# A two-layer trunk on one core: bias rows, masks and some weights issued behind the first modulation, glu halves moved per group, query sums and index scores five channel tiles later

### What does this kernel compute?

```python
cond = silu(c)
for layer in range(2):
    shift, scale, gate = split(cond @ w_ada[layer] + b_ada[layer], 3)
    h = rms_norm(x, norm_g[layer]) * (1.0 + scale) + shift
    (qkv_a, z_a, beta, alpha, glu_in, z_b, q_c, k_c, v_c, z_c, q_i, k_i, w_i, gates) = split_columns(h @ w_in[layer])
    y_a = gated_delta_rule(silu(conv4(qkv_a)), beta, alpha) ... * silu(z_a)
    a_half, b_half = split(glu_in, 2)
    u = conv31(a_half * sigmoid(b_half), conv_b_w[layer]) + conv_b_b[layer]
    y_b = silu(layer_norm(u)) * silu(z_b)
    # top 64 keys per query by score = sum_h w_i * relu(q_i @ k_i); logits get a bias by relative position
    y_c = sparse_attention(rms_norm(q_c), rms_norm(k_c), v_c, q_i, k_i, w_i, rel_bias) * silu(z_c)
    merged = g_a * (y_a @ w_proj_a) + g_b * (y_b @ w_proj_b) + g_c * (y_c @ w_proj_c)
    x = x + gate * (merged @ w_out[layer])
```

### Which lines change?

The masks (`con` beyond its first 256 columns), the eight bias rows and the last quarter's weight chunks 18 to 21 are issued on SyncE's queue behind all `w_ada` loads of the first modulation. The bias rows have eight buffers and one semaphore. In layer 0 ScalarE makes the high part of the last quarter's activations after one cast rather than four, and moves each glu group as soon as it is complete, the second half into a buffer of its own (`glt1`). In both layers the turning of `misc` and the query sums stand ahead of channel tile 6 rather than 1, and the first index scores ahead of tile 9 rather than 4.

```diff
--- before.py
+++ after.py
@@ -61,7 +61,7 @@
 HC = P * HK * GW
 RING = 4
 SPLITS = 4 * RING
-STAGES = 6
+STAGES = 8
 G_IN = KT // HK
 G_PR = CT // HK
 GROUPS = 2 + 1 + 1 + 4 + 6 + 2 + 2 + 2 + 12 + 12 + 4
@@ -213,6 +213,7 @@
         mrow = sb("mrow", 205, [T])
 
         glt = sb("glt", 162, [4, T])
+        glt1 = sb("glt1", 166, [4, T])
         cacc = sb("cacc", 192, [4, T])
         ctan = sb("ctan", 196, [4, T])
         zs = [sb("zs0", 187, [CT, T]), sb("zs1", 195, [CT, T])]
@@ -248,7 +249,7 @@
         rst = sb("rst", 146, [T])
         hotsb = sb("hotsb", 114, [2 * T])
         rbb = sb("rbb", 116, [4, P])
-        stage = sb("stage", 118, [STAGES, 2 * T])
+        stage = [sb("stage0", 118, [6, 2 * T]), sb("stage1", 94, [2, 2 * T])]
 
         ps = nc.alloc_psum_tensor("ps", [P, 8, 512], F32)
         pb = [ps[:, 4 + n, :] for n in range(4)]
@@ -341,9 +342,13 @@
         @block.sync
         def _(sp):
             sp.dma_start(craw[:], cvec).then_inc(sem("c_landed"), 16)
-            sp.dma_start(con[:], consts).then_inc(sem("con_landed"), 16)
+            sp.dma_start(con[:, 0:2 * P], consts[:, 0:2 * P]).then_inc(sem("con_landed"), 16)
             sp.dma_start(hotsb[0:BUCKETS, :], hot).then_inc(sem("hot_landed"), 16)
             sp.dma_start(rbt[0:BUCKETS, :], rel_bias).then_inc(sem("rb_landed"), 16)
+
+            def masks_load():
+
+                sp.dma_start(con[:, 2 * P:], consts[:, 2 * P:]).then_inc(sem("masks_landed"), 16)
 
             def ada_load(n):
 
@@ -405,10 +410,14 @@
                     for n in range(32):
                         ada_load(n)
                         for i, at in ((5, 10), (4, 9), (3, 7), (2, 6), (1, 4), (0, 2)):
-                            if n >= at and (n - at) % 8 == 0:
+                            if n >= at and (n - at) % 8 == 0 and n - at < 24:
                                 chunk(6 * ((n - at) // 8) + i)
-                    chunk(22)
-                    chunk(23)
+                    for i in range(18, 24):
+                        chunk(i)
+                    masks_load()
+                    sp.wait_ge(sem("bias_row"), HEADS)
+                    for h in range(HEADS):
+                        sp.dma_start(skew[h], stage[h // 6][:, h % 6, :]).then_inc(sem("skew_stored"), 16)
                     hc += 24
                     group(wi, second + GW, hc)
                     hc += G_IN
@@ -439,8 +448,7 @@
                             sp.wait_ge(sem("w_used"), h0 - 4 * G_IN + RING)
                         else:
 
-                            for n in range(STAGES):
-                                sp.wait_ge(sem(f"skew{n}"), 16 * len(range(n, HEADS, STAGES)))
+                            sp.wait_ge(sem("skew_stored"), 16 * HEADS)
                         for qb in range(2):
                             keys = P * (qb + 1)
                             src = bass.AP(tensor=skew.tensor, offset=skew.offset + (T - 1 if qb == 0 else P - 1),
@@ -563,11 +571,7 @@
                 act.wait_ge(sem("bias_mm"), h + 1)
                 if h + 4 < HEADS:
                     bias_row(h + 4)
-                if h >= STAGES:
-                    act.wait_ge(sem(f"skew{h % STAGES}"), 16 * (h // STAGES))
-                A.copy(stage[:, h % STAGES, :], ps[:, h % 4, :]).then_inc(sem("bias_row"), 1)
-                act.wait_ge(sem("bias_row"), h + 1)
-                act.dma_start(skew[h], stage[:, h % STAGES, :]).then_inc(sem(f"skew{h % STAGES}"), 16)
+                A.copy(stage[h // 6][:, h % 6, :], ps[:, h % 4, :]).then_inc(sem("bias_row"), 1)
             act.wait_ge(sem("x_landed"), 16)
             act.wait_ge(sem("eps_ready"), 1)
             for q in range(4):
@@ -596,21 +600,25 @@
                     last.then_inc(sem("hh_ready"), 1)
 
                 if layer == 0:
-                    for q in range(4):
+                    for q in range(3):
                         rounds(hc, RING, hc % RING)
                         h_high(q)
                         rounds(hc + RING, 2, (hc + RING) % RING)
                         hc += 6
-                    rounds(hc, RING)
-                    hc += RING
+                    rounds(hc, 1, hc % RING)
+                    h_high(3)
+                    rounds(hc + 1, 5, (hc + 1) % RING)
+                    hc += 6
                     act.wait_ge(sem("w_used"), hc)
                     A.copy(glt[:], pairv(0)).then_inc(gemm_free[0], 1)
+                    rounds(hc, 2)
+                    act.wait_ge(sem("w_used"), hc + 2)
                     tanh_half(pairv(1), pairv(1)).then_inc(sem("glt_ready"), 1)
-                    rounds(hc, 2)
-                    act.wait_ge(sem("glt_free"), 2)
-                    A.copy(glt[:], pairv(2)).then_inc(sem("glu_moved"), 1)
-                    rounds(hc + 2, G_IN - 2, 2)
-                    hc += G_IN
+                    rounds(hc + 2, 2, 2)
+                    act.wait_ge(sem("w_used"), hc + RING)
+                    A.copy(glt1[:], pairv(2)).then_inc(sem("glu_moved"), 1)
+                    rounds(hc + RING, G_IN)
+                    hc += RING + G_IN
                     act.wait_ge(sem("w_used"), hc)
                     tanh_half(pairv(3), pairv(3)).then_inc(sem("glt_ready"), 1)
                 else:
@@ -1096,6 +1104,7 @@
                     if qb == 0:
 
                         pe.wait_ge(sem("g_ready"), L1)
+                        pe.wait_ge(sem("masks_landed"), 16)
                         for n, m in enumerate(("tri", "blk")):
                             M.matmul(pb[0][:, P + n * 16:P + n * 16 + 16], c_(m),
                                      gdec[:].rearrange("p a h -> p (a h)"), start=True, stop=True)
@@ -1136,7 +1145,7 @@
                                       start=True, stop=True)
                     mm.then_inc(sem("norm_ss"), 1)
 
-                inside = {0: {1: [turn_misc, qk_sums], 4: [lambda: index_scores(0)]}, 2: {4: [lambda: turn_probs(0)]},
+                inside = {0: {6: [turn_misc, qk_sums], 9: [lambda: index_scores(0)]}, 2: {4: [lambda: turn_probs(0)]},
                           6: {10: [lambda: turn_probs(1)]},
                           7: {4 * m + 2: [lambda m=m: norm_sums(m)] for m in range(4)}}
                 for n in range(8):
@@ -1536,7 +1545,8 @@
 
                     dve.wait_ge(sem("glt_ready"), 2 * layer + i + 1)
                     pair = 3 if layer == 0 and i else 1
-                    u = V.scalar_tensor_tensor(upad[:, 4 * i:4 * i + 4, pad:], pairv(pair), 1.0, glt[:], ALU.add,
+                    half = glt1 if pair == 3 else glt
+                    u = V.scalar_tensor_tensor(upad[:, 4 * i:4 * i + 4, pad:], pairv(pair), 1.0, half[:], ALU.add,
                                                ALU.mult)
                     if pair == 1:
                         u.then_inc(gemm_free[1], 1)
@@ -1846,6 +1856,7 @@
                                                nsq[m % 2][:], ALU.mult, ALU.mult).then_inc(sem("normed"), 1)
 
                 z_silu(0, 0, zsc)
+                dve.wait_ge(sem("masks_landed"), 16)
                 norm_qk(0, 1)
                 V.drain()
                 prep_inputs(0)
```

### Where does the old version spend its time?

How to read it: one execution, slowest core, us unless ns; L and a number is a source line. 1 busy time by engine, 2 the same in 40 slices (tenths; PEclk the granted TensorE clock), 3 DMA queues, 4 the chain that set the end, 5 groups by cost and what they waited for, 6 DMA issues and landing times.

```text
span 2304.5 us, 40201 instructions
## 1 busy us (share of the span) xinstructions
PE 2231.1 (97%) x16352; PEld 2016.2 (87%) x16352; DVE 1160.9 (50%) x1690; ACT 960.2 (42%) x1050; POOL 1659.6 (72%) x676
## 2 busy tenths in 40 slices
PE   5789999999999999999989999999999999999999
PEld 3789999987779988888989999998777899888899
DVE  5849984845444453543532884675545335421110
ACT  3234454472332544344334344437433254444442
POOL 1458778765555798998867886876655559988876
PEclk8889999999999999999999999999999999999999
DMA  9967645544443589898966674654444348976654
GB/s 372 387 215 227 175 137 175 157 146 136 132 126 108 190 326 332 284 346 322 337 217 179 196 211 134 175 166 144 141 128 134 117 119 308 344 228 189 208 202 156
DMA packets 228842, 479.68 MB, mean 208 GB/s; under 512 B 22080, under 2 KB 26304, under 8 KB 220128
## 3 DMA queue, kind: packets, MB, share of 16 engines
q1 hardware_dynamic: 227392, 475.50, 63.9%
q10 hardware_dynamic: 1312, 2.23, 0.3%
HBM read 471.25 MB, written 6.29 MB: 207 GB/s over the span
## 4 chain that ended last, share of the span: by engine, by line
POOL 49%; issue 36%; PE 15%; POOLq 1%; DVE 0%; ACT 0%; DVEq 0%; ACTq 0%
POOL wl L521 49%; PE ps L915 5%; PE ps L917 5%; PE ps L916 5%; POOLq L520 1%; PE ps L1339 0%; PE ps L1006 0%; POOLq L516 0%; DVE xs L2006 0%; DVE ps L1721 0%; ACT gate L530 0%; POOLq L521 0%; DVEq L1377 0%; ACTq L776 0%; DVEq L1720 0%
## 5 line engine op out<-in xcount | busy, mean ns | idle before, releaser
L521 POOL TENSOR_TENSOR wl<-raw,wh 128x1024 fp32r<-128x1024 f32 x672 | 1659.4, 2482 | 631.9 <-ACT wh L542 630.4
L542 ACT CAST wh<-raw 128x1024 fp32r<-128x1024 f32 x672 | 703.2, 1049 | 1209.0 <-PE ps L917 978.9
L915 PE MATMUL ps<-ah,wh 128*128 128x256 f32 x3008 | 868.8, 289 | 20.6 <-DVE al L1488 14.2
L916 PE MATMUL ps<-al,wh 128*128 128x256 f32 x3008 | 855.7, 284 | 0.0
L917 PE MATMUL ps<-ah,wl 128*128 128x256 f32 x3008 | 855.3, 284 | 0.0
L915 PEld LDWEIGHTS ps<-ah,wh 128*128 128x128 f32 x3008 | 582.3, 194 | 27.4 <-DVE al L1488 14.5
L916 PEld LDWEIGHTS ps<-al,wh 128*128 128x128 f32 x3008 | 582.4, 194 | 4.7 <-issue 4.4
L917 PEld LDWEIGHTS ps<-ah,wl 128*128 128x128 f32 x3008 | 581.8, 193 | 0.0
L915 PE MATMUL ps<-wh,ah 128*128 128x512 f32 (+1 forms) x832 | 326.9, 393 | 1.3 <-POOL wl L521 1.3
L916 PE MATMUL ps<-wl,ah 128*128 128x512 f32 (+1 forms) x832 | 317.6, 382 | 0.0
L917 PE MATMUL ps<-wh,al 128*128 128x512 f32 (+1 forms) x832 | 317.6, 382 | 0.0
(11 more groups left out here) (263 smaller groups left out, 1822.1 us busy)
## 6 DMA issues: line engine op xcount, KB each, us to landing
raw<-w_in SPq DMA_DIRECT2D x512, 512.0 KB, 3.7
modw<-w_ada SPq DMA_DIRECT2D x64, 1024.0 KB, 7.6
adaw<-w_ada SPq DMA_DIRECT2D x64, 512.0 KB, 9.7
raw<-w_out SPq DMA_DIRECT2D x64, 512.0 KB, 4.8
raw<-w_pc SPq DMA_DIRECT2D x32, 512.0 KB, 3.8
raw<-w_pb SPq DMA_DIRECT2D x32, 512.0 KB, 6.7
raw<-w_pa SPq DMA_DIRECT2D x32, 512.0 KB, 4.7
gbias<-b_gate SPq DMA_DIRECT2D x24, 256.0 KB, 4.6
```

The costliest lines, as they stand in the source:

```text
L521: nc.gpsimd.tensor_tensor(wl[:, s], raw[:, s], wh[:, s].bitcast(F32), ALU.subtract).then_inc(sem("w_split"), 1)
L542: A.copy(wh[:, s], raw[:, s]).then_inc(sem("w_rounded"), 1)
L915: M.matmul(o, lh, rh, start=start, stop=False, skip_group_check=True)
L916: M.matmul(o, lh, rr, start=False, stop=False, skip_group_check=True)
```

### How fast was the old version?

| | |
|---|---|
| time, median of 3 (lowest to highest) | 2306.2 us (2304.44 to 2310.54) |
| the profiled execution's own time, and its span | 2306.28 us, 2304.5 us |
| TensorE matmul, weight load | 2231.1 us (97%), 2016.2 us (87%) |
| VectorE, ScalarE, GpSimd | 1160.9 us (50%), 960.2 us (42%), 1659.6 us (72%) |
| GpSimd low part of a chunk (L521, x672) | mean 2482 ns |
| ScalarE cast of a chunk (L542, x672) | mean 1049 ns |

### What was expected?

The prediction took TensorE to bound the kernel except in the first 140 us, where TensorE waits for VectorE's modulation sums. 9.5 us gained less 8 lost gives 2306 − 1.5, about 2304 us, range 2296 to 2312.

### What happened to the run time?

Change in run time: +0.28%.

The kernel became slightly slower: 2311.66 us median (2305.87 to 2316.89, 20 runs) beside 2304.94 us before (2301.25 to 2310.54, 20 runs), a ratio of 1.0028 with a 95% interval of 1.0022 to 1.0034; the medians lie 6.7 us apart. The profiled execution took 2310.15 us, with a span of 2308.4 us; the two profiled spans differ by 3.9 us only.

A forecast was written before the change was run, and what follows sets the result against it.

The forecast's parts named there:

- Both mechanisms: Loads moved behind the first modulation end it about 9.5 us earlier; late query sums make TensorE wait 4 us in each layer.
- both terms of the sum: 9.5 us gained where the first modulation ends earlier, less 8 us of TensorE's waits at the query sums in both layers.
- the head: Start of the kernel, through the first modulation: moved loads end the modulation, and TensorE's unbroken work, about 9.5 us earlier.
- same: Outcome for the whole kernel: time about as before the change, chance 0.56.
- the sign: Whole kernel: 9.5 us gained less 8 us lost, so 1.5 us faster than before.
- slower case: VectorE, not transfers, paces the first quarters: 4 us gained there, 6 us lost in each layer, 2314 us; slower chance 0.15.
- The loss at the sums: Query sums in each layer: two channel tiles no longer hide ScalarE's chain, cast and GpSimd's low part; TensorE waits 4 us.
- The bias rows and masks: Loads moved behind the first modulation: 6.5 us at 0.387 MB/us, for which VectorE's one wait of 11.7 us has room.
- The last quarter: Last part of the first modulation: three weight chunks leave it, 4.1 us of transfers, counted as 3 us.
- the stores fall into a stretch with idle transfers: Stores after the first modulation: they meet idle transfers; no cost was counted.
- the split glu buffers: Convolution in layer 0: starts some 5 us earlier; TensorE does not wait for it, so nothing was counted.
- What hangs on the index scores: Work after the index scores: slips by as much as TensorE does, with no size of its own.

### Why was the prediction wrong?

The main cause of the measured outcome is one line of the change: the query sums and index scores five channel tiles later. It costs about 6 us in each layer (6.1 and 5.9 us with the whole change, 6.1 and 4.6 us alone), which takes more than the reordered head gives. With that line taken back and all else kept the kernel took 2298.33 us, faster than before the change (2306.29 us in the same set of runs, ratio 0.9974); with that line alone in the kernel before it took 2316.15 us, slower (ratio 1.0047).

**Both mechanisms were as forecast; both terms of the sum were mis-sized, in the same direction.** The sum was 9.5 us gained in the head less 8 us lost at the sums, 1.5 us faster, with "same" the likeliest case at 0.56. Measured in the traces at these two places it is 6.0 us less 12.0 us, 6 us slower, and the medians lie 6.7 us apart. The two profiled spans differ by 3.9 us: the trace after wins back 1.5 us between the sums of layer 0 and of layer 1, where TensorE's waits for GpSimd from 310 to 1195 us are 1.1 us in all rather than 2.4, and 0.6 us behind layer 1's sums. The time lies just inside the forecast range of 2296 to 2312 us, but the sign was wrong. The forecast's own slower case (4 us from the head, 6 us lost in each layer, 2314 us, chance 0.15) had the loss right, without a reason for its size.

**The loss at the sums, forecast as 4 us a layer, measured as 6.1 and 5.9.** The loss is measured from the copy of the product ahead of the sums to the cast of the group's ninth chunk. The forecast took the wait alone: ScalarE casts the fifth weight chunk only behind its chain of activations on the sums, 4.06 us (4.05 us measured), then come that cast and GpSimd's low part, which TensorE needs for the chunk, with only two channel tiles of work left to cover it all. The wait came at 3.28 us in layer 0 and 4.17 us in layer 1, close to that. What the forecast left out is the clock behind the wait: TensorE, which had idled, ran at 1.2 GHz for the next 6 us in layer 0, with matmuls 0.213 us apart rather than 0.12 and the index scores at 2.08 us rather than 1.16. For 17 such matmuls and the scores that makes an estimate of 2.5 us, most of the 2.8 us by which layer 0 lost more than its wait; in layer 1 it lost 1.8 us more than its wait. The low clock behind the sums themselves cost no more than before the change (0.67 and 0.50 in two windows of 2 us from 290 us on, 0.60 and 0.55 in the two from 288 us on before). The Trainium skill gives the spacing of single matmuls at the lower clock as columns over 1.2 GHz ("TensorE: Matmul & The Clock Gate", "Back-to-back issue gap"), which for 256 columns makes an estimate of 213 ns; the 0.213 us here agree.

**ScalarE's order is what makes the place late.** Before, the sums stood seven channel tiles ahead of the first chunk that ScalarE had not yet cast, and those tiles hid the chain; five tiles later, two were left. With the late place kept and three casts put ahead of ScalarE's wait for the sums, the kernel took 2299.88 us, a ratio of 0.9974 to before, and 4.5 of the 6.1 us were back. The other 1.6 us came without a wait, with a longer stretch at the lower clock; in the one run with early sums and the stores issued later still there is the same 1.6 us, so that they come of the late place is not shown.

**The head, forecast as 9.5 us, measured as 6.0 at the product ahead of the sums.** The bias rows and masks were put at 6.5 us, their bytes over the transfer rate. The rows that VectorE waited for did come 5.6 us earlier, at 23.83 rather than 29.41 us. But the first quarter's modulation was ready only 3.8 us earlier, since VectorE then waited 0.7 us for ScalarE and 0.9 us more for TensorE's sums, and one of its multiplications took 2.58 us rather than 1.46; the second and third quarters' were ready 5.4 us earlier and the last 7.6. The last quarter gave 2.2 us where 3 were forecast. Then 1.6 us were lost again, a cost that the forecast put at nothing: it said that the stores fall into a stretch with idle transfers, but the next weight chunk stood behind them in SyncE's queue and TensorE waited 1.5 us for it near 155 us. In the one run with those 2.5 MB issued eight chunks later, and the sums early, that chunk was issued at 139.90 us rather than 144.84, the wait was gone and the product ahead of the sums started 9.2 us earlier than before the change. The Trainium skill says that descriptors are consumed in ring order on each DMA engine ("DMA: Bandwidth & Descriptors", "Queues, rings and completion order"); the trace agrees: the chunk was issued at 144.84 us behind the masks and stores, and its cast began at 152.75 us.

**The rest held in the traces.** The convolution's taps began at 160.25 us rather than 170.43, and no wait of TensorE for the convolution stands in the trace before or after; what the split glu buffers bring by themselves no run shows. What hangs on the index scores cost nothing of its own that the trace shows: TensorE's wait for the probabilities is 2.0 us in all before and after.

### What carries over to other kernels?

When a step is moved on one engine, look at which instructions of the other engines stand behind it in their program order: here the next weight cast stood behind a chain of activations, and the distance in work from the moved step to the first uncast chunk decided the cost. Add to any new idle time of TensorE the matmuls behind it that run at the lower clock; here that was 2.8 us on a wait of 3.3 us and 1.8 us on one of 4.2 us. Bytes taken out of a saturated queue shorten the wait for what stood behind them, but the step that waited may then wait for something else: here 5.6 us at the wait were 3.8 us at the first modulation. And the bytes come back in front of whatever is queued behind their new place.

### What did the runs show of the hardware?

A wait of 3.28 us was followed by 6 us at the granted clock of 0.50 though the matmuls just ahead of the wait, from 294.1 to 294.8 us, had been 0.12 us apart again: the clock fell twice around one late step, once behind the sums, nearly all of whose matmuls have one column, and once behind the wait. With the sums early it fell only behind the sums, to 0.60 and 0.55 in two windows of 2 us, and was full from 292 us on.

The stretch at the lower clock behind the sums did not always cost the same, though the matmuls of the sums are the same: with three casts put ahead of the late sums the clock was 0.50 from 290 to 296 us, and with the sums early and the stores issued later 0.50 from 278 to 284 us. Both took 1.6 us more than before the change from the copy of the product ahead of the sums to the cast of the group's ninth chunk, and TensorE had no wait there in either. What decides between the two no run shows.
